# The expert stage of a decoder layer: weights split in two for three fp32r passes, against unsplit fp32 weights in column strips, sorted experts, 17 weight buffers and 8 KB runs in plain order

**Profile.** The page is one execution under the profiler, slowest core; times in us unless marked ns, Lnnn a source line. Parts: engine busy times, 40 slices in busy tenths (PEclk is TensorE's granted clock), DMA queues, the critical chain, the costliest instruction groups (busy, mean ns, idle before and its releaser), DMA issues. The chain is left out here.

```text
span 1175.7 us, 15304 instructions
## 1 busy us (share of the span) xinstructions
PE 1126.9 (96%) x5896; PEld 873.1 (74%) x5896; DVE 954.6 (81%) x1038; ACT 643.5 (55%) x589; POOL 130.1 (11%) x219
## 2 busy tenths in 40 slices
PE   4999999999999999999989999999999999999995
PEld 4986986898698688997757666767667677676772
DVE  3598899789789886466778888888888888888887
ACT  2532344244243323732367777777777777777772
POOL 3120120221022022000210000000000000000022
PEclk9999999999999999999999999999999999999998
DMA  9663885587386468346799999999999999999973
GB/s 223 207 219 107 295 272 162 195 259 245 113 287 239 155 234 242 111 144 215 218 350 342 372 386 377 368 381 380 381 380 387 380 379 380 381 380 387 379 261 106
DMA packets 171340, 331.46 MB, mean 282 GB/s; under 512 B 8395, under 2 KB 45691, under 8 KB 171249
## 3 DMA queue, kind: packets, MB, share of 16 engines
q1 hardware_dynamic: 150752, 263.95, 64.1%
q0 software_dynamic: 20240, 66.02, 17.0%
q10 hardware_dynamic: 272, 0.47, 0.2%
HBM read 294.88 MB, written 36.23 MB: 282 GB/s over the span
## 5 line engine op out<-in xcount | busy, mean ns | idle before, releaser
L1774 DVE TENSOR_TENSOR mlo<-mraw,mhi 128x2048 fp32r<-128x2048 f32 x190 | 434.9, 2289 | 77.6 <-ACT mhi L1331 74.5
L1331 ACT ACTIVATE mhi<-mraw 128x2048 fp32r<-128x2048 f32 x190 | 365.0, 1921 | 84.3 <-PE bank L752 84.3
L752 PE MATMUL bank<-mhi,xg_hi 128*96 128x512 f32 x512 | 203.1, 397 | 0.6 <-DVE xg_lo L1779 0.6
L752 PE MATMUL bank<-mhi,xg_lo 128*96 128x512 f32 x512 | 202.5, 396 | 0.0
L752 PE MATMUL bank<-mlo,xg_hi 128*96 128x512 f32 x512 | 201.3, 393 | 0.0
L1135 ACT ACTIVATE hi<-raw 128x2048 fp32r<-128x2048 f32 x47 | 89.9, 1914 | 195.3 <-PE bank L752 173.2
L1140 DVE TENSOR_TENSOR lo<-raw,hi 128x2048 fp32r<-128x2048 f32 x56 | 128.3, 2290 | 72.0 <-ACT hi L1135 37.7
L752 PE MATMUL bank<-xT_hi,hi 128*128 128x336 f32 x512 | 166.3, 325 | 3.1 <-DVE lo L1140 1.7
L752 PE MATMUL bank<-xT_hi,lo 128*128 128x336 f32 x512 | 164.0, 320 | 0.0
L752 PE MATMUL bank<-xT_lo,hi 128*128 128x336 f32 x512 | 163.9, 320 | 0.0
L1465 DVE SCALAR_TENSOR_TENSOR cT<-W,vec,cT 128x336 f32<-128x336 f32 x240 | 118.6, 562 | 0.0
(11 more groups left out here) (273 smaller groups left out, 1522.6 us busy)
## 6 DMA issues: line engine op xcount, KB each, us to landing
mraw<-in_w_gate_dram SPq DMA_DIRECT2D x64, 1024.0 KB, 12.0
mraw<-in_w_up_dram SPq DMA_DIRECT2D x64, 1024.0 KB, 12.0
mraw<-in_w_down_dram SPq DMA_DIRECT2D x64, 1024.0 KB, 12.5
raw<-in_w_in_dram SPq DMA_DIRECT2D x40, 1024.0 KB, 6.9
st<-in_state_ret_dram POOLq DMA_DIRECT2D x32, 512.0 KB, 5.3
out_dram<-st POOLq DMA_DIRECT2D x32, 512.0 KB, 4.5
raw<-in_w_ret_o_dram SPq DMA_DIRECT2D x8, 1024.0 KB, 5.8
x_slots<-zeros POOLq DMA_DIRECT2D x12, 512.0 KB, 4.3
```

The source lines that it names most:

```text
L752: i = pe.matmul(out, a, b, start=s, stop=e)
L1331: act.activation(mhi[:, v % MH, :], mraw[:, v % MR, :], ACT.Copy).then_inc(mhi_ready, 1)
L1774: dve.tensor_tensor(mlo[:, v % MH, :], mraw[:, v % MR, :], mhi[:, v % MH, :].bitcast(f32), ALU.subtract).then_inc(mlo_ready, 1)
```

**Starting point.**

| what | value |
|---|---|
| times of three runs | 1174.6, 1176.47, 1178.82 us; median 1176.47 us |
| span of the profiled execution | 1175.7 us |
| TensorE matmul busy | 1126.9 us (96%) |
| VectorE busy | 954.6 us (81%) |
| ScalarE busy | 643.5 us (55%) |
| DMA | 331.46 MB, mean 282 GB/s |

**Computes.**

```python
x = _layernorm(alpha * x + mixed, ln1_g, ln1_b)
x = _layernorm(alpha * x + _moe(x, w_router, ...), ln2_g, ln2_b)

def _moe(x, w_router, b_router, w_gate, w_up, w_down):
    ...
    gates = jnp.sum(jax.nn.one_hot(eidx, N_EXPERTS) * wts[..., None], axis=1)
    y = jnp.zeros_like(xt)
    for e in range(N_EXPERTS):           # 16, each with three 1024 x 1024 fp32 matrices
        he = jax.nn.silu(xt @ w_gate[e]) * (xt @ w_up[e])
        y = y + gates[:, e:e + 1] * (he @ w_down[e])
```

**Modification.** The weights aren't split any more: TensorE multiplies them as fp32. A unit is now 256 rows by 1024 columns, and each partition takes two whole rows of it, 8 KB in one run. A unit goes into one of 17 buffers, and is freed by its last matmul. The output columns are laid in two strips of 64 rows of one PSUM bank, so that 64 tokens take four matmuls a unit. The experts from the third on are sorted by their number of tokens: places 0 to 3 are "wide" and have 96 rows, where rows 64 to 95 take matmuls in four strips of 32 rows; the other twelve have 64 rows. SyncE reads the sorted number of the expert from `order_i`. The order of the units is gate and up in turn over the four quarters of the rows, and then down; the token transposes of the next expert come in the middle. The first 17 units are loaded as buffers come free in the gates, the convolution and the output projection ahead. `y_back` is put into buffers that come free at the last gate and up units of the last expert but one and after.

```diff
-CAP = 96
+CAP, LOW = 96, 64
+WIDE = 4
+SORTED = NE - 2
+FIRST_ROW = [CAP * min(e, WIDE) + LOW * max(e - WIDE, 0) for e in range(NE + 1)]
...
+        slot_at = ([late_at, late_at + 8192, persistent, cT_at, cT_at + 8192] + [c_at + 8192 * i for i in range(5)]
+                   + [raw_at + 8192 * i for i in range(6)] + [m_at])
+        NSLOT = len(slot_at)
+        wslot = [at(f"wslot{i}", a, [128, 2048]) for i, a in enumerate(slot_at)]
...
-        def expert_groups(p, following):
-            return ([f"-g{p}0a", f"Fg{p}0", f"-u{p}0a", f"Fu{p}0", f"-g{p}1a", f"Fg{p}1", f"Pht{p}0"]
-                    + [f"Pxt{p}{j}" for j in range(2)] * following + [f"-u{p}1a", f"Fu{p}1", f"-d{p}0a", f"Pht{p}1", f"-d{p}1a",
-                       f"Pd{p}0", f"Pd{p}1"])
-        FIRST = Stage(X1T, ["Pxt0", "Pxt1"])
...
+        def wide(e):
+            return e < WIDE
+
+        def expert_groups(e):
+
+            def pair(q):
+                g, u = (f"0g{e}.3", f"1u{e}.3") if q == 3 else (f"-g{e}.{q}", f"-u{e}.{q}")
+                return [g], [u], [("2" if q == 3 else "-") + f"o{e}.{q}"] * wide(e)
+
+            def down(e_):
+                low = [f"-d{e_}.0", f"-d{e_}.1"] + [f"-e{e_}.0", f"-e{e_}.1"] * wide(e_)
+                return low + [f"-d{e_}.2", f"3d{e_}.3"] + [f"-e{e_}.2", f"4e{e_}.3"] * wide(e_)
+
+            names = []
+            for q in range(4):
+                names += sum(pair(q), [])
+                if q == 1 and e < NE - 1:
+                    names += [f"5x{e + 1}.0", f"6x{e + 1}.1"]
+                if q == 1 and e == NE - 3:
+                    names += ["2back"]
+            return names + [f"7h{e}"] + [f"7k{e}"] * wide(e) + down(e)
...
+        ORDER = []
+        for e in range(NE):
+            ORDER += [(kind, e, q) for q in range(4) for kind in "gu"] + [("d", e, q) for q in range(4)]
...
+        def landed(i):
+
+            return 16 * (i // NSLOT + 1)
+
+        def w_view(i):
+            return wslot[i % NSLOT][:, :].rearrange("p (i n c) -> p i n c", i=2, n=2)
+
+        BACK_AT = AT[f"u{NE - 2}.3"]
+        assert BACK_AT + NSLOT >= len(ORDER)
+        y_back = [at(f"y_back{t}", slot_at[(BACK_AT + t) % NSLOT], [TT, 2, D]) for t in range(NT)]
...
+            def expert_unit(i, e=None):
+
+                kind, at_, q = ORDER[i]
+                w = dict(g=w_gate, u=w_up, d=w_down)[kind][0]
+                src = w[ds(at_ if e is None else e, 1)].rearrange("e (q p i) n -> q p (e i n)", q=4, i=2)[q]
+                sp.dma_start(wslot[i % NSLOT][:, :], src).then_inc(w_full[i % NSLOT], 16)
+
+            def early_unit(i):
+                if i < 2:
+                    sp.wait_ge(group_done, GATE.start())
+                elif i == 2:
+                    sp.wait_ge(group_done, CONV.start())
+                elif i == 3:
+                    sp.wait_ge(clo_ready, 1)
+                elif i < 10:
+                    sp.wait_ge(mlo_done, 2)
+                elif i < 12:
+                    sp.wait_ge(lo_ready, U_WOUT.idx(i - 8) + 1 + LEAD)
+                else:
+                    sp.wait_ge(group_done, WOUT.done("w12"))
+                alone(sp, waits_met)
+                expert_unit(i)
...
-            def pair_unit(v, it):
-                if v >= MR:
-                    sp.wait_ge(mlo_ready, U_PAIR.idx(v, it) + (MLEAD + 1 - MR))
-                    alone(sp, waits_met)
-                more, v = divmod(v, 24)
-                p, u = divmod(v, 12)
-                w, n, half = ((w_gate, 0, u), (w_up, 0, u - 2), (w_gate, 1, u - 4), (w_up, 1, u - 6))[u // 2] if u < 8 else (w_down, u % 2, (u - 8) // 2)
-                e = it * 2 + (2 * more + p)
-                src = w[0][ds(e, 1)].rearrange("e (t p) n -> p (e t) n", p=128)
-                sp.dma_start(T_view(mraw, v % MR), src[:, 4 * half:4 * half + 4, 512 * n:512 * n + 512]).then_inc(mraw_full[v % MR], 16)
...
+                sp.wait_ge(order_ready, 1)
+                now = {}
+                for i in range(NSLOT, len(ORDER)):
+                    at_ = ORDER[i][1]
+                    if at_ > 1 and at_ not in now:
+                        now[at_] = sp.value_load(order_i[0:1, at_ - 2:at_ - 1], min_val=0, max_val=NE - 1)
+                    sp.wait_ge(group_done, read_last(i - NSLOT))
+                    alone(sp, waits_met)
+                    expert_unit(i, now.get(at_))
...
+                pool.wait_ge(group_done, max(read_last(BACK_AT + t) for t in range(NT)))
...
-                def half(stage, v, it, wit, name, kh, xh, xl):
-
-                    pe.wait_ge(mlo_ready, U_PAIR.idx(v, wit) + (1 + MLEAD))
-                    if kh == 0:
-                        room(stage, name, it)
-                    out = bank[stage.bank[name]][0:CAP, :]
-                    wh, wl = T_view(mhi, v % MH), T_view(mlo, v % MH)
-                    mms = []
...
-                        mms += [(out, xh[:, kk, :], wh[:, k, :], kk == 0, False), (out, xh[:, kk, :], wl[:, k, :], False, False),
-                                (out, xl[:, kk, :], wh[:, k, :], False, kk == KT - 1)]
...
+                def main(name, q, x):
+
+                    if q == 0:
+                        room(GAT, name[:-1] + "3", 0)
+                    w = weights(name)
+                    out = bank["gud".index(name[0]) + (name[0] == "d")]
+                    for i in range(2):
+                        for n in range(2):
+                            last = pe.matmul(out[LOW * n:LOW * n + LOW, :], x[:, 2 * q + i, 0:LOW], w[:, i, n, :],
+                                             start=q == 0 and i == 0, stop=q == 3 and i == 1)
+                    last.then_inc(group_done, 1)
+
+                def strips4(out, streams):
+
+                    for s, (x, w, first, end) in enumerate(streams):
+                        last = pe.matmul(out[32 * s:32 * s + 32, :], x, w, start=first, stop=end)
+                    return last
+
+                def over(e, q, x):
+                    if q == 0:
+                        room(GAT, f"o{e}.3", 0)
+                    wg, wu = weights(f"g{e}.{q}"), weights(f"u{e}.{q}")
+                    for i in range(2):
+                        last = strips4(bank[2], [(x[:, 2 * q + i, LOW:CAP], w[:, i, n, :], q == 0 and i == 0, q == 3 and i == 1)
+                                                    for w in (wg, wu) for n in range(2)])
+                    last.then_inc(group_done, 1)
+
+                def over_down(e, q):
+                    if q == 0:
+                        room(GAT, f"e{e}.3", 0)
+                    w = weights(f"d{e}.{q}")
+                    strips4(bank[4], [(hT[:, 2 * q + i, LOW:CAP], w[:, i, n, :], q == 0, q == 3)
+                                         for i in range(2) for n in range(2)]).then_inc(group_done, 1)
...
+                for e in range(NE):
+                    x = xg[:, e % 2]
+                    for j in range(2):
+                        evacuated(f"x{e}.{j}")
+                    for q in range(4):
+                        main(f"g{e}.{q}", q, x)
+                        main(f"u{e}.{q}", q, x)
+                        if wide(e):
+                            over(e, q, x)
+                        if q == 1 and e < NE - 1:
+                            tokens(e + 1)
+                        if q == 1 and e == NE - 3:
+                            pe.wait_ge(back_ready, NT)
+                            turn(GAT, "back", 0, [(bank[2][:, t * TT:(t + 1) * TT], picks_back[:, t, :, :].rearrange("p n c -> p (n c)"), TT) for t in range(NT)])
+                    h_turn(e)
+                    if wide(e):
+                        h_turn_wide(e)
+                    down(e, carried if e == NE - 1 else None)
...
-                def hi_of(v, stage, it, wit):
-                    act.wait_ge(mraw_full[v % MR], (wit * (24 // MR) + (v // MR + 1)) * 16)
-
-                    if v >= MH:
-                        act.wait_ge(group_done, stage.done(U_PAIR.last[v - MH], it))
-                    elif stage is not FIRST:
-                        act.wait_ge(group_done, stage.start(it))
-                    act.activation(mhi[:, v % MH, :], mraw[:, v % MR, :], ACT.Copy).then_inc(mhi_ready, 1)
...
+            link(dve.tensor_copy(cnt[:, :], b[0:TT, NT * NE:(NT + 1) * NE]))
+            link(dve.scalar_tensor_tensor(key[:, :], cnt[:, 2:NE], 2.0 * NE, iota_r[:, 0, 2:NE], ALU.mult, ALU.add))
+            link(dve.tensor_tensor(above[:, :, :], inner(key[:, :]), outer(key[:, :]), ALU.is_gt))
+            link(dve.tensor_reduce(place_of[:, :], above[:, :, :], AX.X, ALU.add))
+            link(dve.tensor_scalar(big[:, :], place_of[:, :], WIDE - 2.5, float(CAP - LOW), ALU.is_gt, ALU.mult))
+            link(dve.tensor_tensor(cnt[:, 2:NE], cnt[:, 2:NE], big[:, :], ALU.add))
+            link(dve.tensor_reduce(most[:, 0:1], cnt[:, :], AX.X, ALU.max))
...
-                def lo_of(v, wit):
-                    dve.wait_ge(mhi_ready, U_PAIR.idx(v, wit) + 1)
```

(247 more changed lines are left out.)

354 lines of the change are left out of this document (126 added, 228 removed).

**Outcome.** Change in run time: -3.8%.

The kernel after takes 1130.75 us (median of 4 runs, 1129.14 to 1135.11), against 1177.64 us for the kernel before beside it: a ratio of 0.9617, 95% interval 0.9588 to 0.9645, or 46.9 us less. That lies 0.75 us above the range of the prediction and 41 us above its likeliest time.

The account below looks back on a forecast made before the run. The prediction took DMA to bound the kernel: from about 592 us, 191 MB at 411 GB/s take 465 us, to about 1057, plus about 30 us, giving 1087; it predicted 1090 us, range 1062 to 1130.

Parts of the forecast that it names:

- The main cause of the gain: Expert stage: TensorE gets less busy, ScalarE and VectorE fall off the path, so DMA bounds; faster by over 0.3%, chance 0.94.
- Both limits stood close together before: Expert stage before: TensorE busy 99.78 of 100 us and DMA full at 381 GB/s; taking one away alone brings little.
- TensorE's cost of a unit: Expert matmuls: two overlapping strips of 64 make a unit 0.9 us, a wide one 1.35 us, against about 2.9 us before.
- a low clock: Expert stage: TensorE, less busy, loses clock; wide experts may then hold back the loads and cost up to 40 us.
- The rate of the loads, 411 GB/s: Weight loads: 51 and 90 ns a packet for 1 and 2 KB runs, extended to 8 KB, give about 411 GB/s.
- the gather is done before: Kernel's end: no split stands behind the last load and the gather is already done, so about 30 us remain.
- the 30 forecast: Kernel's end: about 30 us remain after the last unit lands, where 51 us followed the last load's issue before.
- The sum: Weight loads: 191 MB at 411 GB/s take 465 us from about 592 us, so the last unit lands at about 1057.
- Plain order: Each expert's turn from up to down: some 5 us of waiting on TensorE, hidden behind 17 buffers.

**Why the prediction had the direction right and the time wrong.**

**The main cause of the gain, foreseen.** The kernel before was bound by TensorE's three fp32r passes at 35.1 us an expert. Unsplit fp32 weights in column strips bring a narrow expert to 24.4 us on TensorE, under the 31.9 us of its loads, so that from the ninth expert on the loads set the pace, at 403 to 420 GB/s. The gain comes from loads that are faster and start earlier, and both count only because TensorE is out of the way. The kernel before with 8 KB runs alone took 1177.36 us against 1176.57: faster loads are worth nothing while TensorE sets the pace. The new kernel with 2 KB runs took 1149.38 us, still 27 us below the kernel before, and with 8 KB runs 1130.75: once TensorE is out of the way the longer runs are worth 18.6 us. Of the 17 units loaded ahead of the router nine are more than before, and they are worth 16.7 us: with these nine asked for only after the router it took 1147.47 us. These amounts overlap and aren't to be summed.

**Both limits stood close together before: right.** TensorE was always busy and the DMA engines full, and the forecast was that taking one away alone would bring little. For the longer runs alone that is shown. For TensorE alone the new kernel with 2 KB runs shows the pace: its later experts, bound by loads, take 34.3 to 35.2 us, against 35.1 us before. Its 27 us of gain are about what nine more units ahead are worth at that rate (9.4 MB at 381 GB/s, an estimate of 25 us); the new kernel with 2 KB runs and without these nine wasn't tried, so this split is argued and not shown.

**TensorE's cost of a unit, 0.9 us, and 1.35 us for a wide one: too low by a factor of two.** This is the first step that failed. The forecast took the price from fp32 matmuls in four strips of 16 rows in the kernel before. Their 14.5 us were divided by 128 records of the profile, when the loops issue 64 matmuls: each of these fp32 matmuls leaves two records. Four strips side by side cost 0.9 us and not 0.45. (A smaller slip: 461 records in 100 us at 160 for each 12 units are 34.6 units and not 34.4, which leaves the 2.9 us a unit of the kernel before as they are.) A unit costs 1.83 us, a wide one 1.83 + 0.96 = 2.79 us. Twelve wide ones are 33.5 us, with transposes and waits 36.0 us, so the first four experts were slower than before (36.0 against 35.1 us) and held the loads to 362 to 374 GB/s from 620 to 750 us. With the wide rows left out the kernel took 1119.47 us, 11.3 us less. The forecast had such a hold only in its range, for a low clock. In fact the granted clock was 1.00 from 620 to 850 us, the full level of 2.4 GHz, and the hold came at full clock.

**The rate of the loads, 411 GB/s: right in size, by luck.** Where TensorE waits, 403 to 420 GB/s were measured. But the forecast extrapolated from two rates, one of them read as that of 1 KB runs: 141 GB/s at a DMA share of 0.44, from 500 to 530 us of the kernel before. Three quarters of those bytes (3.1 of 4.2 MB) came in 2 KB runs. Split where the 1 KB runs end, the stretch reads:

```profile
500.00:509.00 9.00, 9.00 (x60) 9.00 (x59) 8.11 (x6) 1.92 (x1) 0.00 (x0) 1.00 0.37 117
509.00:530.00 21.00, 21.00 (x130) 20.09 (x129) 11.67 (x10) 7.09 (x4) 0.00 (x0) 1.00 0.47 151
```

By rate over share that is 316 GB/s for the 1 KB runs and 321 for single units with 2 KB runs, where the steady stream of 2 KB runs gave 381/1.04 = 366. The difference of 320 and 366 was that of single loads and a steady stream, and not that of the run's length. The gain of the longer runs itself is shown, by 375 to 387 GB/s against 403 to 420 in the kernel that differs from it only in the runs. The Trainium skill, HBM Reference, section Specifications (TRN2), says that a core streaming alone measures about 425 GB/s; the 420 to 422 GB/s of the late windows here agree.

**The end: "the gather is done before", wrong.** This is the second step that failed. The forecast had the gather of the first 15 experts' results finished before the last weights land, at no cost. The gather can't start before the last but one expert's result is stored (1068 us), and by then the last weight units are all queued (the last was asked for at 1057.7 us). Its 2.75 MB share the engines with them, and from 1072 to 1098 us all together move 306 GB/s in place of 420:

```profile
1072.00:1098.00 26.00, 13.73 (x50) 3.53 (x46) 5.74 (x5) 1.19 (x2) 2.75 (x3) 0.89 1.02 306
```

Its last part landed 25.9 us after its issue (before, with the weights already in, its parts took 5.7 to 6.7 us), and the last weights at about 1101.5 us. Without the gather the kernel took 1114.46 us, 16.3 us less; in its profile the last weights land at about 1088.5 us, 13 us sooner. With all the matmuls of the carried sum moved behind the last down unit it took 1130.44 us, no gain: the last weights too landed only at about 1101.5 us. So the main cost is the DMA engines' time. A finer order on TensorE, worth some 3 us by estimate, wasn't tried. Why the mixed traffic moves less with the engines fully busy stays open. After the last landing about 28 us remained, near the 30 forecast.

**The sum.** Loads were to end at 1057 us and ended at about 1101.5, 44 us later. By windows of the kernel after: from 590 to 750 us the rate averaged 355 GB/s in place of 411 (9 MB, or 22 us); the traffic, summed over the windows, was some 195 MB and not 191, with the gather left out of the count (about 10 us); the slow end adds 7 us; from 750 to 1070 us the rate was 407, which adds 3 us. That makes 42 us. Of the 22 us the wide rows are about half: without them the rate from 590 to 750 us was 387 GB/s (335, 384, 403 and 404 in its windows), and (387 - 355) x 160 / 411 = 12 us, beside the 11.3 us measured. The rest is there without the wide rows too, most of it before 650 us: loads were counted at the full rate from 592 us on, but the last of the 17 early units had been asked for at 560.8 us and the first refill only at 595.4 us (593.4 without the wide rows).

**Plain order, said to add 5 us of waiting an expert,** cost less: from 780 to 1060 us TensorE waited 7.9 + 6.9 us for the hidden rows and for their transposes, over nine experts, or 1.6 us each, most of it while loads set the pace. From 590 to 745 us it waited 3.7 us in all at the transposes of the wide rows. This is read from the waits; the interleaved order itself wasn't tried.

**What to carry to other kernels.**

Before you divide a row of the profile by its count, count the matmuls that the loops issue: an fp32 matmul may stand in the profile twice. When one engine's work is cut below the loads, cost each phase by itself, since a phase that is some 4 us an expert too slow (36.0 against 31.9 us) holds the loads back even if the average has room. And when loads set the end, every other byte that goes through the same DMA engines late, a gather above all, is on the path, however early its consumer could take it.

**What the runs showed that was not expected.**

Strips of 64 rows pair up fully: 16 records of 512 fp32 columns took 3.65 us, 0.91 us for each pair of matmuls, the same as one full fp32 matmul (before, the 24 that multiply `v_tok` and `kdp` took 22.0 us, in 48 records). So two strips of 64 side by side cost as much as one. TensorE's clock fell little although it was idle a fifth of the time: 0.90 to 1.00 from 850 to 1050 us. And the gather lowered the sum of all traffic, not only the share of the loads: 303 GB/s at a DMA share of 1.03, against 422 at 1.01 without it.
